# A third list of shared expert rows, and at most five expert_u gathers in flight in the first half

**Profiler page.** How to read it: one execution, slowest core, us unless ns; L and a number is a source line. 1 busy time by engine, 2 the same in 40 slices (tenths; PEclk the granted TensorE clock), 3 DMA queues, 4 the chain that set the end, 5 groups by cost and what they waited for, 6 DMA issues and landing times.

```text
span 468.5 us, 4700 instructions; the slowest of 8 cores (465.3 to 468.5 us)
## 1 busy us (share of the span) xinstructions
PE 280.7 (60%) x1710; PEld 115.3 (25%) x1710; DVE 143.3 (31%) x293; ACT 50.9 (11%) x88; POOL 67.2 (14%) x75
## 2 busy tenths in 40 slices
PE   0399879756955665657656665416513474677473
PEld 0196335211821221101013224205201120011010
DVE  0232121000401000000011072467999999900001
ACT  2321210000001000200000001101550100010000
POOL 2100000000000000000000017300413334475000
PEclk9999889999975556555557566555665675677867
DMA  7999999999999999999999999999999999999981
GB/s 207 332 339 334 343 329 348 340 334 334 342 339 344 341 343 336 332 341 339 329 343 343 341 347 334 337 317 338 343 346 338 344 345 318 317 339 337 337 309 58
DMA packets 22637, 152.96 MB, mean 327 GB/s; under 512 B 3664, under 2 KB 3920, under 8 KB 4052
## 3 DMA queue, kind: packets, MB, share of 16 engines
q1 hardware_dynamic: 13104, 94.51, 59.7%
q0 software_dynamic: 9216, 57.71, 36.4%
q10 hardware_dynamic: 296, 0.45, 0.4%
HBM read 161.80 MB, written 0.26 MB: 346 GB/s over the span
## 4 chain that ended last, share of the span: by engine, by line
SPq 30%; DMA 27%; issue 15%; DVE 12%; PE 9%; another core or an unknown queue 3%; ACT 2%; DVEq 1%; POOL 0%; POOLq 0%; ACTq 0%
SPq L251 30%; DMA ring<-weights 15%; DMA ring<-expert_v,v_idx 9%; DVE xnT L880 3%; PE ps L347 3%; DMA x_nat<-x_window 3%; DVE x_nat L888 2%; PE ps L312 2%; PE ps L538 2%; PE ps L337 1%; PE ps L488 1%; DVE x_nat L815 0%; DVE x_nat L827 0%; POOL ring L293 0%
## 5 line engine op out<-in xcount | busy, mean ns | idle before, releaser
L312 PE MATMUL ps<-ring,xnT 128*32 128x256 f32 (+1 forms) x512 | 67.1, 553 | 32.0 <-DMA ring<-weights 32.0
L880 DVE SCALAR_TENSOR_TENSOR xnT<-ring,ps 128x2048 f32<-128x2048 f32 x32 | 71.1, 2283 | 0.2 <-DVE x_nat L871 0.2
L538 PE MATMUL ps<-ring,x_nat 128*32 128x512 f32 x256 | 47.0, 829 | 29.5 <-DMA ring<-expert_v,v_idx 27.9
L284 POOL DMA_INDIRECT ring<-expert_u,idx x32 | 30.2, 943 | 213.6 <-DVE idx L844 171.2
L312 PEld LDWEIGHTS ps<-ring,xnT 128*32 128x32 f32 (+1 forms) x512 | 23.9, 139 | 74.9 <-issue 72.2
L440 PE MATMUL ps<-ring,mixT 128*32 128x512 f32 x128 | 31.0, 1057 | 17.5 <-DMA ring<-weights 16.7
L293 POOL DMA_INDIRECT ring<-expert_v,v_idx x32 | 31.7, 990 | 32.4 <-DVE xnT L880 22.4
L312 PE MATMUL ps<-ring,work 128*32 128x256 f32 x256 | 23.1, 510 | 9.3 <-DMA ring<-weights 9.3
L464 PE MATMUL ps<-ident,x_nat 128*128 128x128 f32 x64 | 15.3, 405 | 18.2 <-DVE idx L844 9.4
L538 PEld LDWEIGHTS ps<-ring,x_nat 128*32 128x32 f32 x256 | 7.4, 126 | 69.0 <-issue 69.0
L464 PEld LDWEIGHTS ps<-ident,x_nat 128*128 128x128 f32 x64 | 13.5, 305 | 19.9 <-issue 19.9
(11 more groups left out here) (214 smaller groups left out, 241.8 us busy)
## 6 DMA issues: line engine op xcount, KB each, us to landing
ring<-weights SPq DMA_DIRECT2D x88, 1024.0 KB, 33.3
x_nat<-x_window SPq DMA_DIRECT2D x2, 1024.0 KB, 10.8
ring<-expert_u,idx POOLq DMA_INDIRECT x32, 20.6
ring<-expert_v,v_idx POOLq DMA_INDIRECT x32, 20.2
smalls<-small ACTq DMA_DIRECT2D x1, 297.5 KB, 8.5
out<-work SPq DMA_DIRECT2D x1, 128.0 KB, 1.7
out<-work ACTq DMA_DIRECT2D x1, 128.0 KB, 1.8
sxT<-gains ACTq DMA_DIRECT2D x1, 18.0 KB
```

Source lines behind the costliest of these rows:

```text
L284: pool.indirect_dma_start(ring[:, slot(n), :], None, expert_u, bass.IndirectOffsetOnAxis(ap=idx[:, g, k:k + 1], axis=0))\
L312: last = nc.tensor.matmul(ps[g * rows_of:(g + 1) * rows_of, bank, 0:width], lhs(k, g), w[:, kk * 1024 + g * width:kk * 1024 + (g + 1) * wi ...
L538: last = nc.tensor.matmul(ps[b * OWN:(b + 1) * OWN, 4, :], spread[:, g, k, :], v[:, b * BLOCK:(b + 1) * BLOCK], start=False, stop=g == 1 a ...
L880: nc.vector.scalar_tensor_tensor(out=products[k % 2], in0=u, scalar=1.0, in1=x_rep, op0=ALU.mult, op1=ALU.mult, accum_out=dots[:, g, k:k + ...
```

**Starting point.**

| | before |
|---|---|
| median of 3 runs | 468.52 us (468.25 to 469.65) |
| the profiled execution | 470.45 us, span of its slowest core 468.5 us |
| spans of the 8 cores | 465.3 to 468.5 us |
| busy: TensorE, VectorE, ScalarE, GpSimd | 60%, 31%, 11%, 14% |
| moved by DMA | 152.96 MB, mean 327 GB/s |
| gather queue (q0), whole span | 9216 packets, 57.71 MB |
| gather queue from 290 us on | 8976 packets, 55.90 MB |
| first `expert_u` gather issued | 279.15 us |
| last product of `expert_u` ends | 408.2 us |
| last `expert_v` sum begins | 461.55 us |

**Task.**

```python
idx = jnp.take_along_axis(i1, a, axis=-1) * N_KEYS + jnp.take_along_axis(i2, bsel, axis=-1)
gate = jax.nn.softmax(sc.astype(jnp.float32), axis=-1).astype(xn.dtype)
...
u = jnp.take(expert_u, ib, axis=0)
act = jax.nn.gelu(jnp.einsum('td,thkd->thk', xb, u), approximate=False)
vv = jnp.take(expert_v, ib, axis=0)
return jnp.einsum('thk,thkd->td', gb * act, vv)
```

**Modification.** The second half gets a list of its own: `find_shares(2)` looks up its choices in the table of the second half, between the products 8 and 9 of the first half; `routes(2)` runs on ScalarE after the first half's `spread` is copied; `count_sharers(2)` adds to the counts of list 1 in one bank; `shared_part(2)` adds into the second half's `spread`; `weigh(1)` moves the weights. The last list needs no new big buffers: its matrices lie in `turned` and `mixT`, which are free by then. Apart from this, GpSimd waits ahead of gather `k` >= 5 of the first half's `expert_u` until gather `k` - 5 has landed.

```diff
+IN_FLIGHT = 5
...
-        to_column = [t.rearrange("p (r n) -> p r n", r=SHARES) for t in (turned, work[:, D:2 * D])]
+        to_column = [t.rearrange("p (r n) -> p r n", r=SHARES) for t in (turned, work[:, D:2 * D], turned)]
...
                         free_slot(pool, n)
+                        if g == 0 and k >= IN_FLIGHT:
+                            wait_landed(pool, u_tile(0, k - IN_FLIGHT))
                         pool.indirect_dma_start(
...
-                count_sharers(1, True, True)
+                count_sharers(1, True, False)
                 main_part(0, True, False)
                 shared_part(0, False, True).then_inc(mixed, 1)
                 shared_part(1, True, False)
+                count_sharers(2, False, True)
...
                         if g == 0 and k == HALF:
+                            shared_part(2, False, False)
                             main_part(1, False, True).then_inc(mixed, 1)
...
-                    act.wait_ge(shares_found, i + 1)
+                    act.wait_ge(shares_found, (1, 3, 3)[i])
...
+                    if g == 0:
+                        routes(2)
...
-                    table = (named[0], named_or_own)[i]
+                    table = (named[0], named_or_own, named[1])[i]
...
-                    dve.wait_ge(counted, g + 1)
+                    dve.wait_ge(counted, (1, 3)[g])
...
-                    lists = ((0, 1), ())[g]
+                    lists = ((0, 1), (2,))[g]
...
                 find_shares(1)
-                for k in range(6, 12):
+                for k in range(6, 9):
+                    dot(0, k)
+                find_shares(2)
+                for k in range(9, 12):
                     dot(0, k)
                 look_beyond(0)
```

More of the change, by code:

```diff
@@ L148, in hybrid_layer @@
         share_key, share_i, share_acts, share = four(1), four(3).bitcast(U32), per_share(), four(1)
-        alone, share_f, same_key = ([after_window(TOPK) for _ in range(2)], [four(3) for _ in range(2)],
-                                    [per_share() for _ in range(2)])
+        alone, share_f, same_key = ([after_window(TOPK) for _ in range(3)], [four(3) for _ in range(3)],
+                                    [per_share() for _ in range(3)])
         turned = sxT[:, :, :].rearrange("p k m -> p (k m)")
@@ L154, in hybrid_layer @@
         own_names, named_or_own = work[:, 2 * D - TOPK:2 * D], work[:, D - TOPK:2 * D]
-        to_column = [t.rearrange("p (r n) -> p r n", r=SHARES) for t in (turned, work[:, D:2 * D])]
+        to_column = [t.rearrange("p (r n) -> p r n", r=SHARES) for t in (turned, work[:, D:2 * D], turned)]
         to_row = [rows[:, 2 * i:2 * i + 2, :].rearrange("p a t -> p (a t)").rearrange("p (r m) -> p r m", m=P)
-                  for i in range(2)]
+                  for i in range(2)] + [mixT[:, :, :].rearrange("p c t -> p (c t)").rearrange("p (r m) -> p r m", m=P)]
         products = [xnT[:, i * UC:(i + 1) * UC, :].rearrange("p k t -> p (k t)") for i in range(2)]
@@ L509, in shared_part @@
                     for r in range(SHARES):
-                        last = nc.tensor.matmul(ps[:, SPREAD_BANKS[i], :], to_row[i][:, r, :], to_column[i][:, r, :],
+                        last = nc.tensor.matmul(ps[:, SPREAD_BANKS[(i + 1) // 2], :], to_row[i][:, r, :], to_column[i][:, r, :],
                                                 start=start and r == 0, stop=stop and r == SHARES - 1,
@@ L883, in find_shares @@
                 def find_shares(i):
-                    dve.wait_ge(names_copied, 4 * (i + 1))
-                    table = (named[0], named_or_own)[i]
+                    dve.wait_ge(names_copied, (4, 8, 8)[i])
+                    table = (named[0], named_or_own, named[1])[i]
                     for half in (slice(0, HALF), slice(HALF, TOPK)):
-                        last = nc.vector.max_index(spot_i[:, half], idx_f[:, 0, half], table)
+                        last = nc.vector.max_index(spot_i[:, half], idx_f[:, i // 2, half], table)
                     chain(last)
                     chain(nc.vector.tensor_scalar(spot_f, spot_i, float(P), None, ALU.add))
-                    if i == 0:
+                    if i != 1:
                         dve.wait_ge(spots_known, 1)
@@ L913, in give_shares @@
                     chain(nc.vector.tensor_tensor(share_acts, same_key[i],
-                                                  acts[:, 0, :].unsqueeze(1).broadcast_to([P, SHARES, TOPK]), ALU.mult))
+                                                  acts[:, i // 2, :].unsqueeze(1).broadcast_to([P, SHARES, TOPK]), ALU.mult))
                     chain(nc.vector.tensor_reduce(share[:, 0, :], share_acts, AX_X, ALU.add))
@@ L935, in weigh @@
                         of = kept
-                    chain(nc.vector.scalar_tensor_tensor(out=unused, in0=of, scalar=0.0, in1=beyond[:, g, :],
+                    chain(nc.vector.scalar_tensor_tensor(out=unused, in0=kept, scalar=0.0, in1=beyond[:, g, :],
                                                          op0=ALU.is_equal, op1=ALU.mult))
                     nc.vector.tensor_tensor(v_idx[:, g, :], unused, idx[:, g, :], ALU.add).then_inc(v_idx_ready, 1)
-                    nc.vector.tensor_tensor(spread[:, g, :, :], of.unsqueeze(2).broadcast_to([P, TOPK, OWN]),
+                    nc.vector.tensor_tensor(spread[:, g, :, :], kept.unsqueeze(2).broadcast_to([P, TOPK, OWN]),
                                             same_token[:, 0:OWN].unsqueeze(1).broadcast_to([P, TOPK, OWN]), ALU.mult)\
```

**Outcome.** The kernel needs nearly the same time, 0.39% less.

| | before | changed |
|---|---|---|
| median of 8 runs, side by side | 469.19 us (468.25 to 470.64) | 467.17 us (466.62 to 468.92) |
| ratio | | 0.9961, 95% interval 0.9950 to 0.9973 |
| the profiled execution | 470.45 us, slowest span 468.5 us | 468.92 us, slowest span 467.4 us |
| spans, cores 0 to 3 | 465.3 to 467.4 us | 459.9 to 463.2 us |
| spans, cores 4 to 7 | 465.9 to 468.5 us | 463.4 to 467.4 us |

What follows compares the result with a forecast made beforehand. The prediction took the kernel to be bound by gather-queue transfers where the change acts; 0.74 MB fewer at 338 GB/s gave 468.5 - 2.2 = 466.3 us, range 463.3 to 469.2, with the added search just fitting the slack.

Steps and rivals of the forecast that it cites:

- a full queue is the bound: From 290 us the gather queue alone keeps 16 DMA engines at 99 to 100%, near 335 GB/s, until some 5 us before the last sums.
- moves of other engines' work bring nothing by themselves: Where the change acts, only bytes taken out of the gather queue, or gaps put into it, move the end.
- 4 to 6 points of the second half's rows: Second half's gathers: a single list should skip about 90 of 2048 rows, 0.74 MB, 2.2 us at 338 GB/s.
- the rows that must be read because they receive: Second half's gathers: part of the single list's saving is lost on receiving rows; no separate size given.
- the third search: Adds 7.5 us of VectorE before the tenth product; second half's gathers from the tenth on, issued at 354.06 us, come that much later.
- hardly any slack: Queued bytes last until about 362.6 us, so the tenth gather, 7.5 us after 354.06 us, just fits.
- The way to the other side: Slow stretch stays, queue dry some 2 us at tenth gather, again at first expert_v gathers, few rows saved: 471.3 us; slower 0.13.
- TensorE's slow stretch: Around 293 us, single matmuls have 1.09 us idle before them; the limit may shorten this, bringing VectorE forward to pay for the search.
- the prediction's own sum: Bytes of the skipped second-half rows over the queue's rate: 0.74 MB at 338 GB/s, 2.2 us off 468.5 us.

**Why the prediction was right.**

The forecast was 466.3 us from 468.5, that is 2.2 us less. Side by side the medians were 469.19 and 467.17 us, and the ratio is 0.9961, 1.8 us less.

The main cause, outright: the kernel is bound by its transfers, and the third list takes 0.72 to 0.99 MB a core out of the gather queue. Two runs show it. With all the added work and the limit, but no row skipped for the third list, the kernel took 470.44 us. Its ratio is 1.0026 against 0.9961, 3.1 us apart, for 1.07 MB on core 5, one of the two cores that end last. With 0.64 to 1.04 MB a core left out of the kernel before, and nothing of the change in it, the ratio was 0.9960. The rate itself did not change: from 300 to 450 us the eight cores move 335 to 336 GB/s before and 336 to 337 GB/s after.

- That a full queue is the bound, and that moves of other engines' work bring nothing by themselves: right. The limit of five gathers in flight, put alone into the kernel before, brought VectorE some 10 us forward on one die and the ratio was 0.9999.
- That the list is worth 4 to 6 points of the second half's rows, about 0.74 MB: right. It was 25.5% against 20%, and 0.85 MB on core 5. The forecast named the rows that must be read because they receive and did not size them: they are 0.22 MB more to read on core 5, and 1.07 MB are saved from there.
- That the third search takes 7.5 us of VectorE and fits with hardly any slack, the queued bytes lasting to about 362.6 us: right in the main, and this was the step that carried the risk. With the list but without the limit, core 3 issued the gather behind the search at 362.49 us. Its queue was empty from 361 us, and the rows came from about 364 us on, so the 1.7 us from issue to arrival, which the forecast left out, had to come out of the slack too. The rate fell to 215 GB/s from 360 to 370 us and to 270 GB/s from 410 to 420 us, and the kernel took 471.29 us, ratio 1.0026. The way to the other side that the prediction named has this mechanism: a dry spot at the tenth gather and a second loss later. The second was not at the first `expert_v` gathers as it said (they go out from 380 us on, at 345 GB/s), but some 30 us after them. That its 471.3 us is met to the digit is luck: it assumed few saved rows and began at 468.5 us, while the run saved all of them and was 1.2 us slower than a kernel of 469.67 us.
- That the limit may shorten TensorE's slow stretch, in which it gets an instruction only every 0.7 us or so, and so pay for the search: right, and it decides whether the saving is kept. The prediction left it at "may", and with the row of one core it could not see that the stretch sits on one die only (first search at 297 to 300 us on cores 4 to 7, 287 to 289 us on cores 0 to 3). That the lateness and not the limit does it was shown by 12 us of added scans in the changed kernel: with the limit in place and the same rows skipped it took 473.15 us, ratio 1.0075.
- The size: 1.8 us measured, 2.2 us forecast. The nearness is partly luck, since 0.85 MB, the bytes measured on core 5, would by the prediction's own sum have been 2.5 us at 338 GB/s. What the sum left out is the tail. In both kernels the engines do not run out together, and core 5's last rows come on a few of them. Its windows (DMA share and GB/s last), first before the change, then after it:

```profile
447.00:450.00 3.00, 3.00 (x16) 0.69 (x16) 0.00 (x0) 0.00 (x0) 0.00 (x0) 0.50 1.01 347
450.00:453.00 3.00, 2.20 (x16) 0.19 (x8) 0.00 (x0) 0.00 (x0) 0.00 (x0) 0.71 1.02 336
453.00:456.00 3.00, 1.18 (x12) 0.19 (x8) 0.00 (x0) 0.00 (x0) 0.00 (x0) 0.86 0.69 257
456.00:459.00 3.00, 2.54 (x12) 0.23 (x8) 0.00 (x0) 0.00 (x0) 0.00 (x0) 0.57 0.39 164
```

```profile
447.00:450.00 3.00, 2.94 (x16) 0.23 (x8) 0.00 (x0) 0.00 (x0) 0.00 (x0) 0.52 0.85 276
450.00:453.00 3.00, 1.39 (x12) 0.19 (x8) 0.00 (x0) 0.00 (x0) 0.00 (x0) 1.00 0.55 227
453.00:456.00 3.00, 1.99 (x12) 0.31 (x16) 0.00 (x0) 0.00 (x0) 0.00 (x0) 0.55 0.14 57
456.00:459.00 3.00, 3.00 (x16) 0.38 (x16) 0.00 (x0) 0.00 (x0) 0.00 (x0) 0.50 0.06 27
```

Before, the queue stops being full at about 453 us and its last rows land at about 461 us; after, at about 448 and 459 us. The full part ends 5 us earlier and the last rows only 2 us, with a share of 0.06 at the end, which by estimate is one engine of 16. On core 0 the tail does not grow: its last rows land at about 458 us before and 453 us after. That fits the uneven gain. By median spans (of before, those of 35 runs beside the experiments) core 5 went from 467.0 to 465.5 us and core 0 from 464.4 to 460.1 us with 0.90 MB less, and the slowest core is what is timed. This part is read from one execution of each kernel and was not tested; why the last rows fall on so few engines is open.

**What to carry to other kernels.**

When transfers are the bound, count the bytes that a change takes away, net of those it adds, and then look for the first moment at which an engine that issues the next transfer comes later than the queued bytes last; a saving is kept only if there is no such moment on any core. Here the two halves of the change were worth -0.39% together, and -0.01% (the limit) and +0.26% (the list) alone: time both alone before crediting either. Look at the last microseconds too: bytes saved are worth their full time only if all engines run out of work together. Read the same instruction's start on all eight cores, since a stall can sit on one die and be invisible on the other.

**What the runs showed of the hardware.**

- There is a stretch in which TensorE gets an instruction only every 0.7 us or so (single matmuls of 0.37 us with 0.89 to 1.62 us of idle time before each), while gathers are issued every 1.2 us and weight tiles still land. In the three traces without a limit it was there on the four cores of one die and not on the other: cores 4 to 7 in the kernel before, cores 0 to 3 with the list alone and with rows left out. It begins after six to ten gathers have been issued. VectorE's first scan came 8 to 12 us later on that die than on the other (medians of four cores). With nine in flight it was shorter (first scan at 291.8 to 295.0 us on one die), and it was in none of the four traces with five. What it is that TensorE lacks there the profile doesn't name ("issue"), and it was not settled.
- A skipped row costs too little to be seen. In the kernel before, core 5 moved 324 GB/s over 26 us (390 to 416 us) in which 37% of the rows were skipped, against 338 GB/s where 20% were. The changed kernel, in the same stretch and with as large a share skipped, gives more, so the 4% are not the price of the small packets:

```profile
DMA packets 1932, 8.92 MB, mean 343 GB/s; under 512 B 845, under 2 KB 845, under 8 KB 845
```

- The 16 DMA engines of a core do not finish a queue of gathers together: on core 5 the rate fell over the last 8 us (before) and 11 us (after), down to 25 to 27 GB/s.
